# A linear recurrence's square roots in groups of four units instead of eight, with shorter rings and four input tiles

### Which function is being tuned?

```python
h = rms_norm(x, norm_gain[l])
z = jnp.einsum("bsd,de->bse", h, w_in[l])
...
xc = causal_depthwise_conv(x_lru, conv_w[l], conv_b[l])     # width 4
y_lru = rg_lru(xc, w_r, b_r, w_i, b_i, lam) * jax.nn.silu(g_lru)
...
def rg_lru(x, ...):              # S = 4096, 8 blocks of 128 channels
    r  = sigmoid(einsum("bshi,hij->bshj", xh, w_r) + b_r)
    ig = sigmoid(einsum("bshi,hij->bshj", xh, w_i) + b_i)
    log_a = -8.0 * r * softplus(-lam)
    a = exp(log_a)
    u = sqrt(-expm1(2.0 * log_a)) * (ig * xf)
    h[t] = a[t] * h[t-1] + u[t]  # written as an associative scan
...
att = diff_attention(q, k, v, rel_bias, lam)                # 8 heads, causal
x = x + einsum("bse,ed->bsd", concat([y_lru, y_att]), w_out[l])
```

### Which lines change?

The roots are taken every four turns (n = 5, 9, ... 65), one instruction over four units each time. The scan runs six turns behind the projection instead of ten, and the rings `aa`, `uu` and `sg` lose four units each, `a2` goes from eight to four. With the room, the input tiles `xa` become four, and the first four loads are issued at the start; the gain vector `gb`, which lay in two units of `sg`, gets room of its own.

```diff
-LAG = 10
-R_AA, R_UU, R_SG = 9, 10, 11
+LAG = 6
+R_AA, R_UU, R_SG = 5, 6, 7
+NXA = 4
...
-    A2r = sb("a2", [128, 8, 512], F32, at)
+    A2r = sb("a2", [128, 4, 512], F32, at)
...
-    xa = [sb("xa%d" % i, [128, 2, D], F32, at) for i in range(2)]
+    xa = [sb("xa%d" % i, [128, 2, D], F32, at) for i in range(NXA)]
...
-    gb = SGr[:, 9:11, :].rearrange("p a b -> p (a b)")
+    gb = sb("gb_s", [128, D], F32, at)[:]
...
-            for hc in range(2):
+            for hc in range(NXA):
                 e.dma_start(out=xa[hc][:], in_=x_d[...]).then_inc(sem["d_xa%d" % hc], 16)
             e.dma_start(out=gb, in_=gb_d).then_inc(sem["d_gb"], 16)
...
-            for hc in range(2, 16):
-                e.wait_ge(sem["v_xs"], 2 * (hc - 1))
+            for hc in range(NXA, 16):
+                e.wait_ge(sem["v_xs"], 2 * (hc - NXA + 1))
...
-                if n >= 9 and n % 8 == 1:
-
-                    for i in range(2):
-                        e.wait_ge(sem["v_na2"], n - 9 + 4 * i + 4)
-                        e.activation(out=A2r[:, 4 * i:4 * i + 4, :], in_=A2r[:, 4 * i:4 * i + 4, :], func=AF.Sqrt, bias=ONE_UP).then_inc(sem["a_mm"], 1)
+                if n >= 5 and n % 4 == 1:
+
+                    e.wait_ge(sem["v_na2"], n - 1)
+                    e.activation(out=A2r[:], in_=A2r[:], func=AF.Sqrt, bias=ONE_UP).then_inc(sem["a_mm"], 1)
...
-                    uq, mq = UUr[:, q % R_UU, :], A2r[:, q % 8, :]
-                    e.wait_ge(sem["a_mm"], 2 * (q // 8) + (q % 8) // 4 + 1)
+                    uq, mq = UUr[:, q % R_UU, :], A2r[:, q % 4, :]
+                    e.wait_ge(sem["a_mm"], q // 4 + 1)
...
-                    if k >= 8:
-                        e.wait_ge(sem["v_um"], k - 7)
+                    if k >= 4:
+                        e.wait_ge(sem["v_um"], k - 3)
```

More of the change, by code:

```diff
@@ L40 @@
         "p_set", "v_rb", "v_bon", "v_set", "v_lp", "v_ls", "a_set", "v_small",
-        "d_xa0", "d_xa1", "d_gb", "v_idb", "a_sq", "g_mh", "g_rs", "v_xs", "p_tr", "a_ev", "v_ev",
+        "d_xa0", "d_xa1", "d_xa2", "d_xa3", "d_gb", "v_idb", "a_sq", "g_mh", "g_rs", "v_xs", "p_tr", "a_ev", "v_ev",
         "d_wrg", "d_wig", "d_wl0", "d_wl1", "v_dg", "v_halo", "p_x", "p_c", "p_g", "p_gt",
@@ L261, in _ @@
             e.dma_start(out=hk8[:], in_=bass.AP(vrow_d.tensor, 0, [[1, 128], [384, 8], [1, 256]])).then_inc(sem["d_hk8"], 16)
-            for hc in range(2, 16):
-                e.wait_ge(sem["v_xs"], 2 * (hc - 1))
-                e.dma_start(out=xa[hc % 2][:], in_=x_d[hc * 256:(hc + 1) * 256, :].rearrange("(j p) d -> p j d", p=128)
-                            ).then_inc(sem["d_xa%d" % (hc % 2)], 16)
+            for hc in range(NXA, 16):
+                e.wait_ge(sem["v_xs"], 2 * (hc - NXA + 1))
+                e.dma_start(out=xa[hc % NXA][:], in_=x_d[hc * 256:(hc + 1) * 256, :].rearrange("(j p) d -> p j d", p=128)
+                            ).then_inc(sem["d_xa%d" % (hc % NXA)], 16)
             for n in range(NU):
@@ L606, in squares @@
             def squares(hc):
-                e.wait_ge(sem["d_xa%d" % (hc % 2)], 16 * (hc // 2 + 1))
+                e.wait_ge(sem["d_xa%d" % (hc % NXA)], 16 * (hc // NXA + 1))
                 if hc >= 2:
@@ L610, in squares @@
                 for j in range(2):
-                    e.activation(out=xs[hc % 2][:, j, :], in_=xa[hc % 2][:, j, :], func=AF.Square, accum_out=col(small, SM_SS + hc * 2 + j)
+                    e.activation(out=xs[hc % 2][:, j, :], in_=xa[hc % NXA][:, j, :], func=AF.Square, accum_out=col(small, SM_SS + hc * 2 + j)
                                  ).then_inc(sem["a_sq"], 1)
@@ L773, in scaled @@
                 for j in range(2):
-                    e.scalar_tensor_tensor(out=xs[hc % 2][:, j, :], in0=xa[hc % 2][:, j, :], scalar=col(small, SM_RSTD + hc * 2 + j), in1=gb,
+                    e.scalar_tensor_tensor(out=xs[hc % 2][:, j, :], in0=xa[hc % NXA][:, j, :], scalar=col(small, SM_RSTD + hc * 2 + j), in1=gb,
                                            op0=ALU.mult, op1=ALU.mult).then_inc(sem["v_xs"], 1)
@@ L834, in _ @@
                     e.wait_ge(sem["a_aa"], k + 1)
-                    if k >= 8:
-                        e.wait_ge(sem["v_um"], k - 7)
-                    e.scalar_tensor_tensor(out=A2r[:, k % 8, :], in0=ak, scalar=-1.0, in1=ak, op0=ALU.mult, op1=ALU.mult).then_inc(sem["v_na2"], 1)
+                    if k >= 4:
+                        e.wait_ge(sem["v_um"], k - 3)
+                    e.scalar_tensor_tensor(out=A2r[:, k % 4, :], in0=ak, scalar=-1.0, in1=ak, op0=ALU.mult, op1=ALU.mult).then_inc(sem["v_na2"], 1)
                 if q >= 0:
```

### What does the profiler show before the change?

How to read it: one execution, slowest core, us unless ns; L and a number is a source line. 1 busy time by engine, 2 the same in 40 slices (tenths; PEclk the granted TensorE clock), 3 DMA queues, 4 the chain that set the end, 5 groups by cost and what they waited for, 6 DMA issues and landing times.

```text
span 2370.8 us, 52310 instructions; the slowest of 8 cores (2361.8 to 2370.8 us)
## 1 busy us (share of the span) xinstructions
PE 2001.9 (84%) x16752; PEld 1148.2 (48%) x16914; DVE 1353.4 (57%) x3298; ACT 1567.3 (66%) x2117; POOL 151.8 (6%) x282
## 2 busy tenths in 40 slices
PE   2688989858889888888988988888898888889999
PEld 1333333326456446545645654554565456554444
DVE  2668878886556565555656556565555665443121
ACT  2777777744777777777777777777777777891000
POOL 1110000000000000100000010001000001000000
PEclk8899989979999999999999999999999999999999
DMA  6461211002000200200020020002000001333775
GB/s 135 174 87 32 43 30 34 23 23 19 4 8 6 24 6 8 24 6 8 6 24 8 6 26 6 6 8 22 8 9 6 6 6 23 64 99 113 233 236 186
DMA packets 102930, 106.57 MB, mean 45 GB/s; under 512 B 53731, under 2 KB 87948, under 8 KB 102668
## 3 DMA queue, kind: packets, MB, share of 16 engines
q1 hardware_dynamic: 45772, 69.13, 9.5%
q0 software_dynamic: 52288, 17.30, 7.2%
q10 hardware_dynamic: 4608, 16.78, 1.7%
HBM read 86.93 MB, written 33.57 MB: 51 GB/s over the span
## 4 chain that ended last, share of the span: by engine, by line
PE 53%; ACT 18%; issue 15%; DVE 9%; DMA 3%; another core or an unknown queue 1%; DVEq 1%; ACTq 1%; POOL 0%; SPq 0%; POOLq 0%
PE ps L559 14%; ACT pt L722 11%; PE ps L524 9%; PE ps L593 9%; PE ps L491 8%; PE ps L473 5%; ACT rq L687 2%; PE ps L418 2%; DVE uu L818 1%; PE ps L439 1%; PE ps L482 1%; DVE uu L810 1%; DMA xa<-x 1%; ACT a L671 1%
## 5 line engine op out<-in xcount | busy, mean ns | idle before, releaser
L722 ACT ACTIVATE pt<-ps 128x1024 bf16<-128x1024 f32 (+3 forms) x1152 | 1046.5, 954 | 249.3 <-PE ps L525 247.3
L559 PE MATMUL ps<-Vh,pt 128*128 128x129 bf16 x8448 | 590.3, 221 | 25.7 <-DVE pt L992 16.0
L559 PEld LDWEIGHTS ps<-Vh,pt 128*128 128x128 bf16 x8448 | 512.1, 98 | 147.0 <-issue 113.9
L524 PE MATMUL ps<-qT,kT 64*128 64x512 bf16 (+3 forms) x1152 | 373.6, 365 | 152.3 <-ACT pt L722 131.3
L525 PE MATMUL ps<-qT,kT 64*128 64x512 bf16 (+3 forms) x1152 | 378.1, 369 | 0.0
L491 PE MATMUL ps<-wvg,xT 128*128 128x256 bf16 x2048 | 304.7, 277 | 12.5 <-DVE gf L889 6.9
L473 PE MATMUL ps<-xT,wqk 128*128 128x512 bf16 x951 | 253.3, 385 | 10.9 <-ACT rq L682 4.3
L524 PEld LDWEIGHTS ps<-qT,kT 64*128 64x128 bf16 x1152 | 86.0, 93 | 342.0 <-issue 330.8
L992 DVE TENSOR_TENSOR pt<-pt,biasT 128x512 bf16<-128x512 bf16 (+1 forms) x312 | 178.6, 584 | 116.8 <-ACT pt L722 115.7
L491 PEld LDWEIGHTS ps<-wvg,xT 128*128 128x128 bf16 x2048 | 173.0, 99 | 106.0 <-issue 89.1
L593 PE MATMUL ps<-wo,mixc 128*128 128x512 bf16 x1003 | 220.1, 379 | 1.3 <-issue 0.3
(11 more groups left out here) (102 smaller groups left out, 2141.1 us busy)
## 6 DMA issues: line engine op xcount, KB each, us to landing
xa<-x SPq DMA_DIRECT2D x16, 1024.0 KB, 5.9
mixc<-mixscr SPq DMA_DIRECT2D x8, 2048.0 KB, 14.2
xres<-x SPq DMA_DIRECT2D x32, 512.0 KB, 7.8
out<-ores ACTq DMA_DIRECT2D x32, 512.0 KB, 5.8
mixscr<-ylb SPq DMA_DIRECT2D x64, 128.0 KB, 1.9
mixscr<-yat SPq DMA_DIRECT2D x64, 128.0 KB, 1.9
wl<-w_in POOLq DMA_DIRECT2D x16, 256.0 KB, 6.5
wqk<-w_in POOLq DMA_DIRECT2D x16, 256.0 KB, 8.2
```

Of the source, the lines that this page charges most:

```text
L524: e.matmul(ps[:, b, c0:512], kT[h % 2][0:64, kb * 128:(kb + 1) * 128], qT[h % 2][0:64, qc * 512 + c0:(qc + 1) * 512], start=True, stop=True)
L559: r = e.matmul(ps[:, 4 + a // 3, o0:o0 + 129], pt[f % NPT][:, comp, j * 128:(j + 1) * 128], Vh[h % 2][:, kb, 0:129], start=(kb == 0 and a ...
L722: e.activation(out=pt[g % NPT][:, :, c0:512], in_=ps[:, b:b + 2, c0:512], func=AF.Exp).then_inc(sem["a_exp"], 1)
```

### What were the times without the change?

| | |
|---|---|
| median time | 2374.94 us (2373.56 to 2378.61) |
| profiled execution | 2372.36 us, span 2370.8 us on the slowest core |
| TensorE matmul busy | 2001.9 us (84%) |
| ScalarE busy | 1567.3 us (66%) |
| VectorE busy | 1353.4 us (57%) |
| chain that ended last | PE 53%, ACT 18%, issue 15%, DVE 9%, DMA 3% |
| `xa<-x` loads | 16 of 1024 KB, 5.9 us each from issue to landing (median) |

### What happened to the run time?

Run time went up by 1.0%.

The changed kernel takes 2400.57 us (2399.09 to 2400.79), 1.0103 times the time before, 95% interval 1.0084 to 1.0123. It is slower, and the time lies just above the upper end of the predicted range. In the profiled executions the spans differ by 2399.2 - 2370.8 = 28.4 us.

What follows compares the result with a forecast made beforehand. VectorE was taken to bound the recurrence, hardly idle except behind the roots. Interruptions 20, prologue 3, drain -12 and tiles -5 summed to 6 us slower: 2381 us, between 2361 and 2400.

Steps and rivals of the forecast that it cites:

- VectorE's wait for the root: In each interruption of the recurrence, VectorE's product still waits 3.8 us, behind one table load and one root.
- the seven added interruptions: Behind the prologue, 7 interruptions at 6.1 us become 14 at 3.8 to 5.3: 10 to 31 us more, likeliest 20.
- one more in the prologue: One further interruption by roots falls into the prologue and costs about 3 us.
- the drain: After the last root, four units remain instead of eight, at 3.06 us each on VectorE alone: 12.2 us less.
- the tiles: In the prologue, four input tiles remove waits of some 6 us each; counted as 5 us less, uncertain by as much.
- The wait of the casts behind the root: In each interruption, evictions start 1.9 us sooner, so VectorE's cast loses 0 to 1.5 us instead of 2.3.
- The 2.3 us: Before the change, the cast's loss per root group, taken as 13.9/6; with 3.8 us it made an interruption 6.1 us.
- The way to the other side: Shorter interruptions leave TensorE no slow stretch and the prologue gains its full waits: -11 us, 2364 us; faster had 0.28.

### Why was the prediction wrong?

The main cause of the slowdown is that halving the groups doubled the interruptions of the recurrence without making one much cheaper: one cost 6.8 us before and 5.5 us after, and there are 14 of them instead of 7 between turn 9 and turn 65, where the changed kernel takes 32.5 us longer. Of the 5.5 us, 3.8 are VectorE's wait for the root just taken, and the other 1.7 come from TensorE's lower clock behind the gap. A turn that no root disturbs takes 4.84 us in both traces (a unit's output `ylb` starts at 307.40 and the next at 312.24 us in the changed kernel). The table below counts from the roots of turn 9 to the last roots but one, so that the end of the recurrence stays out. With 4.84 us for each turn and six convolution setups of 0.86 us taken off, what is left for one interruption is:

| Kernel | turns, us | interruptions | us for one |
|---|---|---|---|
| before: roots every eight turns | 48, 278.49 | 6 | 6.8 |
| changed: roots every four turns | 52, 328.49 | 13 | 5.5 |
| changed, TensorE kept busy in the gaps | 52, 307.48 | 13 | 3.9 |
| changed, square for root, no table load | 52, 296.31 | 13 | 3.0 |
| before, but roots every four turns | 52, 310.99 | 13 | 4.2 |

So 14 times 5.5 us stand against 7 times 6.8, which is 29 us more; most of the rest of the 32.5 is the 2.85 us that VectorE now waits for the last root, where it waited 0.31 us before. The prediction's sum was 20 us for the seven added interruptions, 3 for one more in the prologue (the first eight turns, with the norm), -12 for the drain (the units left behind the last root) and -5 for the tiles, together 6. The profiled stretches give 32.5 us for the turns behind the prologue, 7.3 for the prologue with its tiles, -12.2 for the drain and 0.9 for the rest, and the spans come out 28.4 us apart; the ratio of the times is 1.0103.

Point by point:

- **VectorE's wait for the root stays at 3.8 us each time: right.** It was 3.8 us in the rows of before and is 37.9/10 after. One table load and one root over four units stood ahead of the first product before, and still do.
- **The wait of the casts behind the root falls from 2.3 to between 0 and 1.5 us, taken at about 0.7 in the likeliest case: the step that failed.** It measured 1.7 us. The casts are VectorE's copies of a convolved unit to bf16, which TensorE's gate matmuls read; they wait for ScalarE to evict the convolution. The prediction put their whole wait down to evictions that come late, and expected most of it to go with the second root, which ends 1.9 us sooner. The trace of before shows two waits in each interruption. One is 0.77 us long, at the cast right behind the root. The other is 1.15 to 2.68 us long, at the cast of the next turn, behind matmuls at TensorE's lower clock (timeline of the kernel before, rows of DVE and PE):

```profile
300.72 0.43 DVE L824 CAST xcb<-xc 128x512 bf16<-128x512 f32 x1 [0.77 <-ACT xc L644]
...
301.29 0.59 PE L452 MATMUL ps<-xcb,wrg 128*128 128x512 bf16 x1 [4.58 <-DVE xcb L824]
...
302.10 3.62 PE L418 MATMUL ps<-xT,wl 128*128 128x512 bf16 x8
...
307.97 0.43 DVE L824 CAST xcb<-xc 128x512 bf16<-128x512 f32 x1 [2.30 <-ACT xc L644]
```

Only the first of the two went with the second root; the other stayed, at 1.7 us instead of 2.0 on average. In the changed kernel, behind the root that starts at 315.25 us, TensorE still stood still for 3.83 us; then the granted clock was 0.50, its lower level (1.2 of 2.4 GHz), eight matmuls took 3.62 instead of 1.89 us, and the following turn's cast waited 2.54 us. Over 180 to 440 us the granted clock was 0.95 before and 0.90 after. With 14 unused matmuls put into each gap it was 1.00, the casts waited 0.2 us in all of this stretch, and the time fell to 2376.67 us, against 2399.09 for the same kernel without them (both timed together, the latter with two input tiles). That run shows some 22 us of clock in the changed kernel. The Trainium skill, page "TensorE: Matmul & The Clock Gate", section "HAM oscillation — how this bites in real kernels", describes such a loop, in which a gap in each round lets the clock fall and the next round starts slow; this trace agrees, by its 0.50 behind the gap.
- **The 2.3 us were themselves misread.** The stretch from 180 to 440 us holds six roots, but the casts of the sixth come at 440.42 us and later. The 13.9 us belong to five interruptions, 2.8 us each, and an interruption cost 3.8 + 2.8 = 6.6 us by these rows, not 6.1.
- **The forecast of 20 us for the seven added interruptions was therefore too small: 32.5 us measured**, just past its upper bound of 31. One more in the prologue was put at 3 us; the stretch up to turn 9 grew by 7.3, of which 1.6 had already come about when the last squares started (127.16 before, 128.75 after).
- **The drain is 12.2 us shorter: right for the four units less, and right to a tenth by luck.** The last table load to attention took 29.99 us before and 17.78 after, with 3.06 us for a unit in both. But the last root now holds VectorE up for 2.85 us instead of 0.31, which the forecast left out; it does not show in the 17.78 because the load itself starts later beside VectorE's work.
- **Four input tiles save 5 us in the prologue: wrong, they saved nothing.** The waits for tiles are off the chain, but turns there still take about 12 us, through squares, GpSimd's small steps, scale and transposes, each waiting for the one ahead; the prediction named that loop and held it for only nearly as long. And the loads in front held up the bias setup: its table landed at 40.0 us instead of 34.0, which eats the first tile's wait of 5.87 us. With two tiles put back alone TensorE starts on that table at 33.4 us instead of 40.3, and the ratio of the times was 1.0113 (1.0095 to 1.0131), the same within its interval.
- **The way to the other side, an interruption too short for TensorE to slow down, did not come about.** TensorE's gap went from 4.35 to 4.58 us before to 3.66 to 3.83 us after, and behind each of the 14 gaps eight matmuls took 2.82 to 3.62 us. With roots that need no table the gap was 2.24 to 2.69 us; there the eight matmuls took 1.89 us in eight of 14 interruptions and 2.72 to 3.47 us in the other six, and the granted clock from 180 to 440 us was 0.97.

A rival reading was that the short lag, not the number of interruptions, is to blame. It holds a part. With the old lag and rings and only the roots moved to every fourth turn, the stretch from turn 9 to turn 65 took 332.67 us: 13 us of the 32.5 come with the roots alone, and the other 19 with the shorter lag and rings. In that kernel the roots are ready four turns before the scan needs them, so VectorE no longer waits for them, as it did for 3.8 us both before and after; an interruption cost 4.2 us. By the times, all taken on one chip, the roots alone brought 2371.83 to 2387.39 us, 15.6 us more; the shorter lag and rings, with the drain that they save, brought it to 2399.09, another 11.7. Neither of the two alone explains the result, and no run parts the lag from the rings. Nearly half of an interruption goes with the table switch: with a square in the root's place, which needs no other table, the changed kernel took 2357.21 us, and an interruption 3.0 us. What the unused matmuls would bring the kernel before, whose gaps are longer, no run shows.

The Trainium skill, page "ScalarE: Activation LUTs", section "What ACT_TABLE_LOAD costs", gives 1283 ns for a load and a drain of about 1380 ns with it. This trace agrees on the load, 1283 ns each, but shows no drain of that size: the load for the roots starts at 313.96 us, 0.02 us behind the end of the exponential, the root starts 0.01 us behind the end of the load, and ScalarE's interruption is 1.28 + 1.91 + 1.28 = 4.47 us.

### What carries over to other kernels?

An interruption of a pipeline costs its fixed part (here two table loads, the wait of the scan for the first result, and TensorE's slow stretch behind the gap) however little work it holds; halving the batch took only 6.8 - 5.5 = 1.3 us off each and doubled their number. Where a gap on TensorE recurs, price the slow matmuls behind it as a term of its own, read from rows behind an earlier gap, and do not count on a gap that is 0.8 us shorter to save it. Before a wait is divided by a number of events, check that the stretch holds the waits of all of them. When one wait of the engine that sets the pace is taken away (the scan's for its root, the squares' for their tile), the gain is only what the next wait in line leaves of it.

### What did the hardware show that was not expected?

- Fourteen matmuls whose result nobody reads, placed in each gap that TensorE has anyway, made the kernel 22.4 us faster than the version without them that was timed beside it: the granted clock from 180 to 440 us went from 0.90 to 1.00, and the real matmuls behind the gap took 1.89 us for eight instead of up to 3.62.
- The clock fell behind gaps of quite different length, and a shorter gap did not mean a milder fall: eight matmuls took 2.82 to 3.62 us behind gaps of 3.66 to 3.83 us (changed kernel), 3.06 to 3.56 us behind 2.55 to 2.79 us (roots every four turns, old lag), and either 1.89 us or 2.72 to 3.47 us behind 2.24 to 2.69 us (no table load). Behind the 0.64 to 0.81 us that the added matmuls left they always took 1.89 us.
